# Down projection of a SwiGLU FFN as seven half-block products in three passes, with its pieces added to the residual in DRAM

## The chip, the cores and the metric

One Trainium2 chip, all 8 NeuronCores of it, each running the same program on its own half of one of four sequences. There is no traffic between the cores. The metric is the device time of the slowest core in microseconds, lower is better.

## The reference

One decoder block on x of 4 x 2048 x 2048 f32: a token-mixing layer (sparse attention with an indexer, and a chunked gated MLP, merged and projected) and then the channel mixer. Only the last two lines matter here:

```python
x = x + merged @ w_out[l]
h = _rmsnorm(x, norm2_g[l])
x = x + (jax.nn.silu(h @ w_ffn_gate[l]) * (h @ w_ffn_up[l])) @ w_ffn_down[l]
```

D_MODEL is 2048 and D_FF is 5632. Each core computes 1024 tokens of the FFN.

## The kernel before

A planner (`make_order`, with `plan_rest` and `plan_ffn` for the part at hand) writes one list of steps, `o.steps`. Each engine walks this same list and takes the kinds of step that are its own, so the list is the order of every queue: `tensor_engine` (matmuls), `scalar_engine` and `vector_engine` (PSUM reads, norms, sums), `weight_queue` on POOL (all weight loads, cast from f32 in DRAM to 16 bits in SBUF) and `row_queue` on SP (other transfers). An engine waits in its place for the semaphore counts that a step names.

Weights come in blocks into ring slots; the FFN has four slots. `pump` puts a `wload` into the list as soon as the block in the next slot has had its last use (`todo` counts the uses). So a load is issued when the block two places ahead of it in its kind is done.

The FFN runs over the 22 blocks of 256 columns of D_FF (index f2), in four passes of 6, 6, 6 and 4 (`PASSES`). In a pass, gate and up of each f2 (both j) are computed as seven products of half blocks each, in the order P1, P6, P2, P7, P5, P4, P3 (`SLOTS`), eight matmuls of 128x128 by 512 columns for each (L1354). The split is of the 2048 input features, of the 256 columns and of the 1024 tokens in halves; the sums of token halves (`tdiff`, into `hd`) and of weight quarters (`wsum`) are made on DVE, the partial results are read from PSUM (`gu` steps) by DVE and ACT. Only the first block, f2 = 0, is computed plainly. The product of silu(gate) and up goes to `aT`, in bf16, 12 chunks of 128 features by 1024 tokens.

Then the pass projects down: for each of 4 blocks of 512 output columns (dblk) and each slice of up to eight chunks of features, eight token tiles tt, each into its PSUM bank tt, one matmul of 128x128 by 512 columns for each chunk (L1367). After the last slice DVE adds the bank to the residual `x1[tt]` in SBUF (L2007). `x1` is 8 tiles of 128 x 2048 f32 and stays in SBUF through the FFN. In the last pass SP stores each finished piece to `y_own` (L2130). Ahead of the FFN the output projection finishes the token tiles one by one (`o` steps, L1332 on PE, L1906 on DVE), and `xnorm`, `xscale` (L1686) and transposes follow for each.

At a seam from gate and up to down, the first down matmul waits for the last product of the pass (L2000 writes `aT`). At the seam back, the first product waits for a bank that L2007 has read.

Of the kernel before, what the change touches and what calls it, by code (L numbers as in the profile page):

```python
# [35 lines left out]
PASSES = [6, 6, 6, 4]  # L36
# [753 lines left out]
def plan_rest(o, bl):  # L790
# [74 lines left out]
    f2s = [range(sum(PASSES[:i]), sum(PASSES[:i + 1])) for i in range(4)]  # L865
    o.first_ffn = len(o.blocks)
    gu, dn = {}, {}
    for fp in range(4):
# [34 lines left out]
def plan_ffn(o, f2s, gu, dn):  # L903
# [7 lines left out]
    def after(f2, prod, j, nxt):  # L911
# [13 lines left out]
        elif prod == 'P2':  # L925
            out('silu11' if j == 0 else 'a11')
        elif prod == 'P7':
            out('u3')
        elif prod == 'P5':
            out('c22')  # L930
            if j == 0:
                out('silu22')
            else:
                out('a22')
                if nxt is not None:
                    wsum(nxt, 0, 's1')
        elif prod == 'P4':
# [9 lines left out]
        elif prod == 'P3':  # L947
# [5 lines left out]
            else:  # L953
                out('a12')

# [3 lines left out]
    for fp in range(4):  # L959
        for f2 in f2s[fp]:  # L960
# [3 lines left out]
            bank = {}  # L964
            for prod in SLOTS:
                for j in range(2):
# [21 lines left out]
                    after(f2, prod, j, nxt)  # L988
                    o.used(blk, u.n)
        o.at['ffn_a', fp] = 4 * f2s[fp][-1]  # L990
        nch = 2 * PASSES[fp]
        for dblk in range(4):
            for f0 in range(0, nch, 8):
                blk = dn[fp, dblk, f0]
                nf = min(8, nch - f0)
                last = f0 + nf == nch
                for tt in range(8):
                    o.use(blk)
                    u = Unit('down', o.n, tt, o.bank_open[tt], blk, (fp, dblk, f0, nf, tt, last), 0, o.cnt['down'], nf)
                    o.n += 1  # L1000
                    o.add('down', u=u)
                    if last:
                        o.opens(tt, 'down')
                    o.used(blk, u.n)
                    if fp < 3 and dblk == 3 and last and tt == 3:
                        for j in range(2):
                            for what in ('s1', 's2'):
                                wsum(f2s[fp + 1][0], j, what)
# [14 lines left out]
class Waits:  # L1023
# [15 lines left out]
    ['cbf', 'gb', 'csm', 'tbl', 'oh', 'cneg', 'mw', 'kdup', 'wsp_in', 'sgu_in', 'y']  # L1039
# [10 lines left out]

    + ['nsq', 'ident16', 'tdiff', 's1', 's2', 's3', 's4', 'p1', 'u2', 'u3', 'c22', 'c21', 'c12', 'silu', 'amul']
# [3 lines left out]
def build(ncores=8):  # L1055
# [3 lines left out]
    ffn_first = {f2: sum(PASSES[:i]) for i in range(4) for f2 in range(sum(PASSES[:i]), sum(PASSES[:i + 1]))}  # L1059
# [34 lines left out]
    with ExitStack() as es:  # L1094
# [97 lines left out]
        aT = R(127.5, 24 * KB, BF16, "p (f t) -> p f t", f=12)  # L1192
        sg = [R(off, 2 * KB, F32) for off in (91.5, 93.5, 175.5, 177.5)]
        hd = {i: R(off, 8 * KB, F16, "p (c t) -> p c t", c=8) for i, off in ((1, 159.5), (2, 167.5), (4, 151.5))}
# [14 lines left out]
        def product(f2, j, prod, blk):  # L1209
# [3 lines left out]
                    'P5': (s1, hd[1]), 'P6': (s2, hd[2]), 'P7': (w21, hd[3])}[prod]  # L1213

# [52 lines left out]
        def tensor_engine(e):  # L1267
# [54 lines left out]
            for w in W:  # L1322
# [35 lines left out]
                elif kind == 'down':  # L1358
                    fp, dblk, f0, nf, tt, last = u.p
                    if u.free[1]:  # L1360
                        q.wait_ge(H[u.free[0]], u.free[1])
                    q.wait_ge(H['w%d' % o.slot_of[u.blk]], o.landed[u.blk])
                    q.wait_ge(H['u'], 4)
                    q.wait_ge(H['amul'], o.at['ffn_a', fp])
                    slot = WIDE[o.slot_of[u.blk]]
                    for c in range(nf):
                        ins = e.matmul(psb[tt], aT[:, f0 + c, tt * 128:(tt + 1) * 128], slot[:, c, :],  # L1367
                                       start=(f0 + c == 0), stop=(last and c == nf - 1))
# [118 lines left out]
        def scalar_engine(e):  # L1487
# [9 lines left out]
            for w in W:  # L1497
# [135 lines left out]
                elif kind == 'out' and u.kind == 'g':  # L1633
                    f2, cc, n = u.p
                    q.wait_ge(H['mm'], u.n + 1)
                    e.activation(out=sg[cc * 2 + n], in_=psb[u.bank], func=AF.Silu).then_inc(SEM['g'])
                elif kind == 'gu':
# [28 lines left out]
        def vector_engine(e):  # L1666
# [9 lines left out]
            for w in W:  # L1676
# [237 lines left out]
                elif kind == 'tdiff':  # L1914
                    i = p[0]
                    if i < 4:
# [4 lines left out]
                        q.wait_ge(H['mm'], o.at['o_done'])  # L1921
# [80 lines left out]
                elif kind == 'down':  # L2002
                    fp, dblk, f0, nf, tt, last = u.p
                    if last:
                        x = x1[tt][:, 512 * dblk:512 * dblk + 512]
                        q.wait_ge(H['mm'], u.n + 1)
                        e.tensor_tensor(out=x, in0=x, in1=psb[tt], op=ALU.add).then_inc(SEM['down'])  # L2007


        def weight_queue(e):  # L2010
            q = Waits(e)
            for w in W:
# [9 lines left out]
                elif kind == 'wload':  # L2022
# [8 lines left out]
                    ring = RING16F[s] if b.w in ('w_gate', 'w_up') else RINGF[s]  # L2031
                    for c0 in range(0, b.K, 8):
# [4 lines left out]
                                        SEM['w%d' % s], 16)  # L2037


        def row_queue(e):  # L2040
            q = Waits(e)
            for w in W:
# [82 lines left out]
                elif kind == 'down':  # L2125
                    fp, dblk, f0, nf, tt, last = u.p
                    if fp == 3 and last:
                        c0 = 512 * dblk
                        q.wait_ge(H['down'], u.k + 1)
                        e.dma_start(out=y_own[tt * 128:(tt + 1) * 128, c0:c0 + 512],  # L2130
                                    in_=x1[tt][:, c0:c0 + 512]).then_inc(SEM['y'], 16)
            q.wait_ge(H['y'], 16 * 32)
# [125 lines left out]
```

## Time and profile before

| | |
|---|---|
| median of 3 runs | 2035.74 us (2033.6 to 2409.58) |
| profiled execution | 2040.98 us, span of its slowest core 2039.2 us |
| spans of the 8 cores | 2019.4 to 2039.2 us |
| PE busy / DVE / ACT / POOL | 97% / 49% / 31% / 7% of the span |
| four stretches of down projection | 1332.6 to 2035.7 us, 1408 matmuls, 304.5 us |

The profile is one execution on the slowest core. Its groups are by line, engine, operation and shape; a matmul's own duration (379 ns for 512 columns) is longer than the distance between two of them, since they are pipelined, so that time for each is the group's busy time over its count. "idle before" is the time that an engine stood still ahead of the group, with what ended it. The DMA share is the mean busy share of the core's 16 DMA engines, and MB counts what is written, so that a weight load reads twice that in f32.

### The profile page before, as it was taken

To read this page: it belongs to the slowest core of one execution; us is meant where nothing else is said; L and a number is where in the kernel's file an instruction comes from. 1 tells how busy PE (TensorE), PEld (TensorE's weight loads), DVE (VectorE), ACT (ScalarE), POOL (GpSimd) and SP (SyncE) were. 2 spreads that over 40 slices of the span, in tenths; PEclk is the share of its full clock that TensorE was granted. 3 is DMA by queue.
4 is the path that set the end of the run, shared out by engine and by line. 5 is a ranking of instruction groups with operands and counts; after the bars stand their busy time and mean duration, and the time that the engine had idled before them with its cause. 6 is when DMAs were issued, how large, how long until landed. Compare 5 with 4: busy or idle time off the path is not lost.

```text
span 2039.2 us, 32551 instructions; the slowest of 8 cores (2019.4 to 2039.2 us)
## 1 busy us (share of the span) xinstructions
PE 1968.5 (97%) x11766; PEld 1033.4 (51%) x11766; DVE 1005.9 (49%) x1779; ACT 634.0 (31%) x1127; POOL 132.9 (7%) x254
## 2 busy tenths in 40 slices
PE   4999999999899999999999999999999999999999
PEld 3895443334444555764458854444444444444444
DVE  2532212678777886016542465523554355523553
ACT  3643564878676654240000521100111001100110
POOL 0010001010000000000000000000000000000000
PEclk9999999999999999999999999999999999999999
DMA  8660338775343455842998344345443454335345
GB/s 210 189 114 8 58 79 146 99 104 84 84 110 93 112 130 139 210 85 46 247 230 211 65 83 83 73 84 92 81 85 63 85 93 92 73 70 103 67 88 180
DMA packets 77787, 221.61 MB, mean 109 GB/s; under 512 B 15232, under 2 KB 17920, under 8 KB 73280
## 3 DMA queue, kind: packets, MB, share of 16 engines
q0 software_dynamic: 36000, 137.37, 39.7%
q1 hardware_dynamic: 41632, 82.16, 12.4%
q8 instruction: 99, 1.62, 0.3%
q14 instruction: 56, 0.46, 0.1%
HBM read 328.27 MB, written 29.88 MB: 176 GB/s over the span
## 4 chain that ended last, share of the span: by engine, by line
PE 89%; DMA 5%; DVE 2%; ACT 2%; issue 1%; POOL 0%; ACTq 0%; DVEq 0%; SPq 0%; POOLq 0%
PE ps L1332 41%; PE ps L1354 25%; PE ps L1367 15%; PE ps L1418 2%; DMA arena<-w_in 2%; PE ps L1463 2%; PE ps L1449 1%; DMA gscr<-arena 1%; PE ps L1430 1%; PE ps L1390 1%; DMA arena<-w_out 1%; DVE arena L1686 1%; PE ps L1375 1%; ACT arena L1504 1%; DMA arena<-x_perm 1%
## 5 line engine op out<-in xcount | busy, mean ns | idle before, releaser
L1332 PE MATMUL ps<-arena 128*128 128x512 bf16 (+3 forms) x5568 | 991.4, 333 | 10.8 <-DMA arena<-w_in 4.7
L1332 PEld LDWEIGHTS ps<-arena 128*128 128x128 bf16 (+2 forms) x5568 | 533.0, 99 | 370.0 <-issue 45.5
L1354 PE MATMUL ps<-arena 128*128 128x512 f16 x2352 | 510.1, 380 | 5.5 <-DVE arena L2007 4.4
L1354 PEld LDWEIGHTS ps<-arena 128*128 128x128 f16 x2352 | 230.3, 98 | 285.1 <-issue 9.3
L1367 PE MATMUL ps<-arena 128*128 128x512 bf16 x1408 | 304.5, 379 | 7.2 <-DVE arena L2000 7.2
L1367 PEld LDWEIGHTS ps<-arena 128*128 128x128 bf16 x1408 | 137.5, 98 | 174.3 <-issue 9.1
L2007 DVE TENSOR_TENSOR arena<-arena,ps 128x512 f32<-128x512 f32 x128 | 87.2, 687 | 218.2 <-PE ps L1367 218.2
L1791 DVE TENSOR_SCALAR_CACHE_REDUCE arena<-arena 128x2048 bf16<-128x2048 f32 (+6 forms) x112 | 172.6, 1541 | 5.2
L1566 ACT ACTIVATE arena<-ps,arena 128x512 bf16<-128x512 f32 (+1 forms) x272 | 159.4, 660 | 33.9 <-PE ps L1418 32.3
L1650 ACT ACTIVATE arena<-ps 128x512 f32<-128x512 f32 x42 | 25.1, 597 | 328.4 <-PE ps L1354 328.4
L1663 ACT ACTIVATE arena<-arena 128x512 f32<-128x512 f32 x63 | 39.7, 630 | 272.7 <-DVE arena L1977 150.6
L1586 ACT ACTIVATE arena<-ps,arena 128x512 bf16<-128x512 f32 (+1 forms) x160 | 96.0, 655 | 45.5 <-PE ps L1449 44.0
L2035 POOL DMA_DIRECT2D arena<-w_in x96 | 51.3, 542 | 821.1 <-PE ps L1332 744.5
L1730 DVE SCALAR_TENSOR_TENSOR arena<-ps,arena 128x512 bf16<-128x512 f32 (+1 forms) x52 | 39.0, 750 | 113.7 <-ACT arena L1547 113.6
L1686 DVE SCALAR_TENSOR_TENSOR arena<-arena 128x2048 bf16<-128x2048 f32 (+1 forms) x24 | 56.3, 2347 | 33.4 <-DMA arena<-c_g1b 11.4
L1504 ACT ACTIVATE arena<-arena 128x1536 bf16<-128x1536 f32 x8 | 11.9, 1484 | 188.9 <-DVE arena L1906 188.2
L1906 DVE SCALAR_TENSOR_TENSOR arena<-ps,arena 128x256 f32<-128x256 f32 x64 | 26.5, 423 | 70.6 <-PE ps L1332 70.6
L1418 PE MATMUL ps<-arena 64*128 64x512 bf16 (+1 forms) x304 | 53.9, 375 | 6.9 <-ACT arena L1586 4.8
L1968 DVE TENSOR_TENSOR arena<-arena,ps 128x512 f32<-128x512 f32 x42 | 28.9, 688 | 62.5 <-PE ps L1354 62.4
L1828 DVE TENSOR_TENSOR arena<-arena 128x512 bf16<-128x512 bf16 (+2 forms) x128 | 43.8, 359 | 31.2 <-ACT arena L1586 26.5
L1463 PE MATMUL ps<-arena 128*128 128x129 bf16 x576 | 52.1, 222 | 5.9 <-DVE arena L1828 5.1
L1390 PE MATMUL ps<-arena 128*128 128x128 bf16 (+1 forms) x384 | 27.5, 228 | 28.9 <-DVE arena L1686 28.9
(133 smaller groups left out, 1280.9 us busy)
## 6 DMA issues: line engine op xcount, KB each, us to landing
arena<-w_in POOLq DMA_DIRECT2D x96, 512.0 KB, 9.5
arena<-w_gate POOLq DMA_DIRECT2D x44, 512.0 KB, 6.9
arena<-w_up POOLq DMA_DIRECT2D x44, 512.0 KB, 9.0
arena<-x_perm SPq DMA_DIRECT2D x16, 1024.0 KB, 6.7
gscr<-arena SPq DMA_DIRECT2D x64, 256.0 KB, 3.4
arena<-gscr SPq DMA_DIRECT2D x64, 256.0 KB, 7.7
arena<-w_down POOLq DMA_DIRECT2D x16, 1024.0 KB, 7.7
arena<-x_perm SPq DMA_DIRECT2D x32, 256.0 KB, 15.8
```

Source lines behind the costliest of these rows:

```text
L1332: ins = e.matmul(out, lhs(c), rhs(c), start=(c == 0), stop=(c == u.mms - 1))
L1354: ins = e.matmul(psb[u.bank], lhs[:, c, :], rhs[:, c, :], start=(first and c == 0), stop=(c == 7), skip_group_check=not first)
L1367: ins = e.matmul(psb[tt], aT[:, f0 + c, tt * 128:(tt + 1) * 128], slot[:, c, :], start=(f0 + c == 0), stop=(last and c == nf - 1))
L1390: ins = e.transpose(pv[:, c * 128:(c + 1) * 128], xn[:, c0:c0 + 128], ident if m < 16 else ident16)
L1418: ins = e.matmul(psb[w.bank[i]][:, 0:wc], qiT[k // 4][64 * a:64 * a + 64, 8 * (k % 4) + g, :], kiT2[64 * a:64 * a + 64, c0:c0 + wc], start ...
L1463: ins = e.matmul(psb[w.bank][:, hh * 130:hh * 130 + 129], PT[w.n % 3][:, (j - g0) * 128:(j - g0 + 1) * 128], V[:, j, h, 0:129], start=(j = ...
L1566: e.activation(out=Rt[slots[i]][:, 0:wc], in_=psb[w.bank[i]][:, 0:wc], func=AF.Relu, scale=absw[:, x:x + 1]).then_inc(SEM['relu_a'])
L1586: e.activation(out=PT[w.n % 3][:, 0:wg], in_=psb[w.bank][:, 0:wg], func=AF.Exp, scale=SCALE, bias=csm[:, 4 + h:5 + h]).then_inc(SEM['ex'])
L1686: e.scalar_tensor_tensor(out=xn, in0=xb, scalar=sc[:, 2:3], in1=GB, op0=ALU.mult, op1=ALU.mult).then_inc(SEM['n_xn'])
L1791: link(e.tensor_scalar(out=hits[:, 0:Sk], in0=acc[k % 2][:, 0:Sk], scalar1=cMid, scalar2=None, op0=ALU.is_ge, op1=ALU.add, accum_out=cCnt))
L2007: e.tensor_tensor(out=x, in0=x, in1=psb[tt], op=ALU.add).then_inc(SEM['down'])
L2035: e.dma_start(out=ring[:, c0 * b.ncols:(c0 + n) * b.ncols], in_=weights[b.w][b.tile, :, r0 * b.ncols:(r0 + n) * b.ncols]).then_inc(SEM['w% ...
```

## The change

`PASSES` becomes 8, 7, 7. The down projection of a pass splits its features (even and odd chunks), its 512 output columns (256 and 256) and its 1024 tokens (two halves of 512) in two each. A `qd` is one of four pairs of 128-token tiles, one from each half. For each dblk and qd seven products of 8 (7) matmuls of 128x128 by 256 columns are computed in the order of `SLOTS`, for qd 0 and 1 alternately and then for 2 and 3. Their sums come from `asum` (activation sums, four for each f2, kept in `asum` and partly over `aT`), and from `wdsum` (weight sums, four for each dblk in two halves each), both on DVE, in f16; `aT` and the down weights are f16 now. Each product's bank is read by ACT (p1, c11) or DVE (u2, u3, c22, c21, c12) into the four 1 KB buffers `ub[qd]`.

The residual no longer stays in SBUF. As each token tile leaves the output projection, SP stores it to `y_own` (`x1_store`), and the space of `x1` is given to `hd`, `asum` and `ub`. Each finished piece of 128 x 256 f32 is added to `y_own` by an accumulating DMA on POOL's queue (`dacc`), 192 in all, which waits for the stores, for its read and for the four earlier pieces of its qd. `x1`'s adds (L2007) and the final stores (L2130) are gone. A down weight block now has 28 uses, all of which end with its dblk.

The diff, cut to its core:

```diff
-PASSES = [6, 6, 6, 4]
+PASSES = [8, 7, 7]
...
-        d.add(0, lambda tt=tt: n2(tt))
+        d.add(0, lambda tt=tt: (n2(tt), o.add('x1_store', tt, o.cnt['o'])))
...
-                o.todo[dn[fp, dblk, f0]] = 8
+                o.todo[dn[fp, dblk, f0]] = 28
...
+    def asums(f2):
+        o.add('asum', f2)
...
         elif prod == 'P2':
             out('silu11' if j == 0 else 'a11')
+            if j == 1 and f2 - 1 in f2s[fp]:
+                asums(f2 - 1)
...
+                else:
+                    o.add('wdsum', fp, 0, 1)
...
+                if nxt is None:
+                    asums(f2)
+                    o.add('wdsum', fp, 0, 2)
...
+            if f2 == f2s[fp][0]:
+                o.turn = 0
...
         for dblk in range(4):
-            for f0 in range(0, nch, 8):
...
+            blks = (dn[fp, dblk, 0], dn[fp, dblk, 8])
+            for pair in ((0, 1), (2, 3)):
+                bank = {}
+                for prod in SLOTS:
+                    for qd in pair:
...
+                        acc = {'P2': 'P1', 'P7': 'P6', 'P4': 'P6', 'P3': 'P5'}.get(prod)
+                        if acc is None:
+                            b = bank[prod, qd] = o.take()
+                            free = o.bank_open[b]
...
+                        o.add('dprod', u=u)
...
+                        o.add('dread', fp, dblk, qd, read, i)
+                        if read[0] == 'c':
+                            o.add('dacc', fp, dblk, qd, read, i)
+                        if pair[0] == 0 and (prod, qd) == ('P1', 1):
+                            o.add('wdsum', fp, dblk, 3)
+                        if pair[0] == 0 and (prod, qd) == ('P2', 1):
+                            o.add('wdsum', fp, dblk, 4)
+                        if pair[0] == 2 and (prod, qd) == ('P5', 3):
+                            if dblk < 3:
+                                o.add('wdsum', fp, dblk + 1, 1)
+                            elif fp < 2:
+                                wsum(f2s[fp + 1][0], 0, 's1')
+                                wsum(f2s[fp + 1][0], 1, 's1')
+                        if pair[0] == 2 and (prod, qd) == ('P4', 3):
+                            if dblk < 3:
+                                o.add('wdsum', fp, dblk + 1, 2)
...
-        hd = {i: R(off, 8 * KB, F16, "p (c t) -> p c t", c=8) for i, off in ((1, 159.5), (2, 167.5), (4, 151.5))}
+        hd = {i: R(off, 8 * KB, F16, "p (c t) -> p c t", c=8) for i, off in ((1, 43), (2, 51), (4, 59))}
+        asum = {i: R(off, 8 * KB, F16, "p (l t) -> p l t", l=8) for i, off in ((1, 67), (2, 75), (4, 27))}
+        wds = {i: R(159.5 + 4 * n, 4 * KB, F16, "p (l n) -> p l n", l=8) for n, i in enumerate((1, 2, 4))}
+        ub = [[R(off + j, 1 * KB, F32) for j in range(4)] for off in (35, 39, 83, 87)]
...
+            return {'P1': (aT[:, 2 * l, t0], w11[:, i]), 'P2': (aT[:, 2 * l + 1, t0], w21[:, i]),
+                    'P3': (asum[4][:, l, t0], w22[:, i]), 'P4': (aT[:, 2 * l + 1, t1], wds[4][:, l]),
+                    'P5': (asum[1][:, l, t0], wds[1][:, l]), 'P6': (asum[2][:, l, t0], wds[2][:, l]),
+                    'P7': (aT[:, 2 * l, t1], w12[:, i])}[prod]
...
+                    if prod == 'P6':
+                        q.wait_ge(H['as'], 4 * f2 + 2)
+                        q.wait_ge(H['dt2'], 2 * (4 * fp + dblk) + 2)
...
+                    for l in range(u.mms):
+                        if prod in ('P1', 'P2'):
...
+                            q.wait_ge(H['amul'], 4 * (sum(PASSES[:fp]) + l))
+                        lhs, rhs = down_product(qd, prod, l, u.blk)
+                        ins = e.matmul(psb[u.bank][:, 0:256], lhs, rhs, start=(first and l == 0),
+                                       stop=(l == u.mms - 1), skip_group_check=not first)
...
-                        q.wait_ge(H['mm'], o.at['o_done'])
+                        q.wait_ge(H['xsta'], 48)
+                        q.wait_ge(H['n_xn'], 24)
...
+                elif kind == 'dacc':
+                    fp, dblk, qd, what, i = p
+                    row, col = int(what[1]) - 1, int(what[2]) - 1
+                    tt, c0 = qd + 4 * row, 512 * dblk + 256 * col
+                    part = ub[qd][{'c11': 3, 'c12': 1, 'c21': 0, 'c22': 2}[what]]
+                    q.wait_ge(H['xsta'], 48)
+                    q.wait_ge(H['xstb'], 80)
+                    q.wait_ge(H['us%d' % qd], 64 * (4 * fp + dblk))
+                    q.wait_ge(H['d_' + what], i + 1)
+                    e.dma_start(out=y_own[tt * 128:(tt + 1) * 128, c0:c0 + 256], in_=part,
+                                accum_op=ALU.add).then_inc(SEM['us%d' % qd], 16)
```

## Rows read from the trace of the kernel before

**Rows 1.** The page: span, busy time by engine, chain that ended last.
```profile
span 2039.2 us, 32551 instructions; the slowest of 8 cores (2019.4 to 2039.2 us)
PE 1968.5 (97%) x11766; PEld 1033.4 (51%) x11766; DVE 1005.9 (49%) x1779; ACT 634.0 (31%) x1127; POOL 132.9 (7%) x254
PE 89%; DMA 5%; DVE 2%; ACT 2%; issue 1%; POOL 0%; ACTq 0%; DVEq 0%; SPq 0%; POOLq 0%
```
**Rows 2.** Timeline of PE: start, length, line, shape, count, idle before.
```profile
1153.22 3.66 PE L1332 MATMUL ps<-arena 128*128 128x256 bf16 x32
...
1213.24 117.57 PE L1354 MATMUL ps<-arena 128*128 128x512 f16 x544 [1.16 <-DVE arena L1951]
1332.62 83.04 PE L1367 MATMUL ps<-arena 128*128 128x512 bf16 x384 [1.81 <-DVE arena L2000]
...
1980.31 55.41 PE L1367 MATMUL ps<-arena 128*128 128x512 bf16 x256 [1.81 <-DVE arena L2000]
```
**Rows 3.** Table by stage: output projection, first gate and up, first down.
```profile
core 7: us, PE busy (x) PEld busy (x) DVE busy (x) ACT busy (x) POOL busy (x), PEclk, DMA share, GB/s
1070.00:1130.00 60.00, 60.00 (x552) 53.77 (x551) 14.44 (x34) 0.00 (x0) 5.06 (x10) 1.00 0.77 184
1213.24:1330.80 117.56, 117.56 (x544) 53.10 (x544) 68.75 (x106) 17.21 (x28) 7.91 (x15) 1.00 0.38 73
1332.60:1415.60 83.00, 82.98 (x384) 37.50 (x384) 21.64 (x32) 0.00 (x0) 5.28 (x10) 1.00 0.48 88
```
**Rows 4.** Waits of PE from 1200 us on: total, times, longest.
```profile
PE ps L1367 <- DVE arena L2000: 7.2, 4, 1.8
PE ps L1354 <- DVE arena L2007: 4.4, 2, 2.2
PE ps L1354 <- DVE arena L1951: 1.2, 1, 1.2
```
**Rows 5.** Groups by line and shape, matmuls: busy us, mean ns, idle before.
```profile
L1367 PE MATMUL ps<-arena 128*128 128x512 bf16 x1408 | 304.5, 379 | 7.2 <-DVE arena L2000 7.2
L1332 PE MATMUL ps<-arena 128*128 128x256 bf16 x2560 | 288.8, 275 | 5.8 <-DMA arena<-w_in 2.6 <-DMA arena<-w_out 2.3 <-DVE arena L1692 0.9
L1367 PEld LDWEIGHTS ps<-arena 128*128 128x128 bf16 x1408 | 137.5, 98 | 174.3 <-issue 9.1
```
**Rows 6.** Groups by line and shape, the other engines.
```profile
L1828 DVE TENSOR_TENSOR arena<-arena 128x512 bf16<-128x512 bf16 x72 | 29.5, 422 | 17.7 <-ACT arena L1586 14.9 <-DVE arena L1794 2.2
L1946 DVE TENSOR_TENSOR arena<-arena 128x1024 f16<-128x1024 f16 x42 | 28.8, 685 | 0.0
L1906 DVE SCALAR_TENSOR_TENSOR arena<-ps,arena 128x256 f32<-128x256 f32 x64 | 26.5, 423 | 70.6 <-PE ps L1332 70.6
L2035 POOL DMA_DIRECT2D arena<-w_up x44 | 23.2, 533 | 54.4 <-PE ps L1367 35.1 <-PE ps L1354 8.7 <-PE ps L1332 8.0
L1601 ACT ACTIVATE arena<-ps 128x256 bf16<-128x256 f32 x48 | 18.3, 383 | 59.0 <-PE ps L1332 59.0
```
**Rows 7.** Timeline of DVE at a start of down and at its end.
```profile
1330.99 0.69 DVE L1987 TENSOR_TENSOR arena<-arena,ps 128x512 f32<-128x512 f32 x1 [1.04 <-PE ps L1354]
1331.78 0.69 DVE L2000 TENSOR_TENSOR arena<-arena 128x512 bf16<-128x512 f32 x1
...
1415.11 0.69 DVE L1951 TENSOR_TENSOR arena<-arena 128x1024 f16<-128x1024 f16 x1
1415.71 2.47 DVE L2007 TENSOR_TENSOR arena<-arena,ps 128x512 f32<-128x512 f32 x4
```
**Rows 8.** Table of the stretches behind the two returns with a stall.
```profile
1417.85:1421.30 3.45, 3.45 (x11) 1.31 (x12) 1.54 (x3) 0.60 (x1) 0.00 (x0) 0.67 0.94 173
1881.65:1885.10 3.45, 3.44 (x16) 1.57 (x17) 1.55 (x3) 0.60 (x1) 0.00 (x0) 1.00 0.92 175
```
**Rows 9.** Timeline of DVE, last tiles of the output projection and tdiff.
```profile
1178.72 2.35 DVE L1686 SCALAR_TENSOR_TENSOR arena<-arena 128x2048 f16<-128x2048 f32 x1 [1.33 <-ACT arena L1518]
...
1183.72 2.35 DVE L1686 SCALAR_TENSOR_TENSOR arena<-arena 128x2048 f16<-128x2048 f32 x1 [1.72 <-ACT arena L1518]
...
1186.59 0.68 DVE L1922 TENSOR_TENSOR arena<-arena 128x1024 f16<-128x1024 f16 x1
```
**Rows 10.** Timeline of the end.
```profile
2033.84 1.89 PE L1367 MATMUL ps<-arena 128*128 128x512 bf16 x8
...
2035.84 0.69 DVE L2007 TENSOR_TENSOR arena<-arena,ps 128x512 f32<-128x512 f32 x1 [0.69 <-PE ps L1367]
```
**Rows 11.** DMA view: first down stretch (83.0 us), then 1980 to 2040.
```profile
DMA  9990000599393000058949300000999897000099
q0 software_dynamic: 1589, 7.23, 47.8%
...
q1 hardware_dynamic: 4608, 8.39, 39.3%
y_own<-arena SPq DMA_DIRECT2D x32, 256.0 KB, 2.8
```

More of the change, by code:

```diff
@@ L909, in wsum, with after @@
         o.add('wsum', f2, j, what)
-    def after(f2, prod, j, nxt):
+    def asums(f2):
+        o.add('asum', f2)
+    def after(f2, prod, j, nxt, fp):
         def out(what):
@@ L958, in plan_ffn @@
             wsum(1, j, what)
-    for fp in range(4):
+    for fp in range(3):
         for f2 in f2s[fp]:
@@ L1049 @@
        'zadd', 'z_out', 'act_chain', 'dve_chain']
+    + ['xsta', 'xstb', 'as', 'dt1', 'dt2', 'dt3', 'dt4', 'd_p1', 'd_u2', 'd_u3', 'd_c11', 'd_c22', 'd_c21', 'd_c12']
+    + ['us%d' % i for i in range(4)]
     + ['nsq', 'ident16', 'tdiff', 's1', 's2', 's3', 's4', 'p1', 'u2', 'u3', 'c22', 'c21', 'c12', 'silu', 'amul']
@@ L1058, in build @@
     W = o.steps
-    ffn_first = {f2: sum(PASSES[:i]) for i in range(4) for f2 in range(sum(PASSES[:i]), sum(PASSES[:i + 1]))}
+    ffn_first = {f2: sum(PASSES[:i]) for i in range(3) for f2 in range(sum(PASSES[:i]), sum(PASSES[:i + 1]))}
+    down_blk = {}
+    for i, b in enumerate(o.blocks):
+        if b.w == 'w_down':
+            fp = max(n for n in range(3) if 256 * sum(PASSES[:n]) <= b.row0)
+            down_blk[fp, b.tile, b.row0 // 128 - 2 * sum(PASSES[:fp])] = i
     ffn_blk = {(f2, j): i for i, b in enumerate(o.blocks) for j, w in enumerate(('w_gate', 'w_up'))
@@ L1636, in scalar_engine @@
                     e.activation(out=sg[cc * 2 + n], in_=psb[u.bank], func=AF.Silu).then_inc(SEM['g'])
+                elif kind == 'dread' and p[3] in ('p1', 'c11'):
+                    fp, dblk, qd, what, i = p
+                    n, b = o.at['dprod', i, 'P1' if what == 'p1' else 'P2']
+                    q.wait_ge(H['mm'], n + 1)
+                    q.wait_ge(H['xstb'], 80)
+                    q.wait_ge(H['n_xn'], 24)
+                    q.wait_ge(H['us%d' % qd], 64 * (4 * fp + dblk))
+                    if what == 'p1':
+                        e.activation(out=ub[qd][0], in_=psb[b][:, 0:256], func=AF.Copy).then_inc(SEM['d_p1'])
+                    else:
+                        e.activation(out=ub[qd][3], in_=psb[b][:, 0:256], func=AF.Copy).then_inc(SEM['d_c11'])
                 elif kind == 'gu':
@@ L2030, in weight_queue @@
                         q.wait_ge(H['pb'], 32)
-                    ring = RING16F[s] if b.w in ('w_gate', 'w_up') else RINGF[s]
+                    ring = RING16F[s] if b.w in ('w_gate', 'w_up', 'w_down') else RINGF[s]
                     for c0 in range(0, b.K, 8):
@@ L2124, in row_queue @@
                                         SEM['x1%s%d' % ('a' if tt < 6 else 'b', c4)], 16)
[L2125 to L2132, printed above, removed]
+                elif kind == 'x1_store':
+                    tt, done = p
+                    q.wait_ge(H['o'], done)
+                    e.dma_start(out=y_own[tt * 128:(tt + 1) * 128, :], in_=x1[tt]).then_inc(
+                        SEM['xsta' if tt < 3 else 'xstb'], 16)
         with nc.Block() as block:
```

161 lines of the change are left out of this document (125 added, 36 removed).

## The prediction

> **What bounds the kernel now.** I read the page first. PE is busy 97% of the span and carries 89% of the chain that ended last; DVE (49%), ACT (31%) and POOL (7%) lie beside it [rows 1]. So a matmul removed is worth its time, as long as nothing else becomes late. Then the timeline of PE: the FFN is four stretches of gate and up products (L1354) with four stretches of down projection (L1367) behind them, and PE stands still only at the seams [rows 2]. The table by stage says that the granted clock is 1.00 in the down stretches, that DVE works 21.6 of 83 us there, and that the DMA engines are half busy (0.48) [rows 3]. The waits of PE name the seams: 7.2 us in four waits of 1.8 us at the starts of down, 4.4 us in two of 2.2 us at returns to gate and up, 1.2 us at the first [rows 4].
>
> **Removed: matmuls.** Before: 44 chunks x 4 column blocks x 8 token tiles = 1408 matmuls of 512 columns, 304.5 us, 216 ns each [rows 5]. After: for each of 22 chunk pairs, 4 column blocks and 4 row pairs, seven matmuls of 256 columns: 2464. Half the columns is not half the time by itself, since the weight load is still 98 ns [rows 5] and now comes once per 256 columns. The nearest rows are the 256-column projections. Over all 2560 they show 112.8 ns each (288.8 us), but that holds stretches at a low clock. In 60 us of the output projection at clock 1.00, 552 of them fill the stretch: 108.7 ns [rows 3]. There PEld is busy 53.8 of 60 us and PE never waits for it, so it is covered, with some 10 ns to spare. I take 108.7: 2464 x 0.1087 = 267.8 us, a gain of **36.7 us**. At 112.8 it would be 277.9 and a gain of 26.6; that is one bound.
>
> **Added on DVE.** One column block takes 14 products x 2 pairs x 8 matmuls x 0.1087 = 24.3 us in the first pass (21.3 in the other two, with 7). In it DVE does 20 PSUM reads of 128x256, near the 423 ns of L1906, and eight weight sums of 128x1024 f16 (six of them or fewer elements later), near 685 ns [rows 6]: 8.5 + 5.5 = 14 of 24.3 us. The 128 residual adds of 0.69 us go. ACT takes 8 copies at 383 ns, 3 us. Both are hidden by PE. Within the block the order gives each read room: P4 of a quarter starts three products after its u3 read, and wds[2] is ready 0.6 us after P4 of the last quarter, while P6 starts 1.7 us into the next block. The four asum operations for each f2 (4 x 0.42 at the most [rows 6]) lie under 21.7 us of gate and up products, in which DVE is 58% busy (68.75 of 117.6 us) [rows 3]: nothing.
>
> **Seams.** At a start of down, the last product ends at 1330.81; c12 and a12 follow on DVE, and PE resumes 1.81 us later [rows 2, 7]. After the change P1 runs all but its last chunk in that time, which leaves 1.05 us; then P1 of the second quarter covers until 2.8 us. But P6 needs four dependent sums (4 x 0.42) and the two wds[2] halves (2 x 0.69), all queued behind a12: ready at 5.1 us. So a second stall of 2.3 us: 3.35 x 3 = 10.1 us against 7.2 before, **+2.9**. At returns to gate and up the two stalls of 2.19 come from the last residual adds behind four wsum [rows 7]. There are now two returns, each with c12 of the last quarters behind s1 and s2, about 1.1 us each: 2.2 for 4.4, **-2.2**. After one stall of 2.19 us the clock stood at 0.67 over the next 3.4 us, and after the other not (1.00) [rows 8]: a drop costs 1.7 us. I count one for each longer stall of the new starts, less the one of now: **+3.4**.
>
> **Stores and tail.** The eight x1 stores go out while tile after tile is finished, about 5 us apart; tdiff starts at 1186.6, some 30 us after the third tile was complete at 1156.9 [rows 2], and n_xn 24 is done by DVE itself ahead of tdiff [rows 9]: nothing. At the end, the last matmul is followed by 0.69 us of DVE and a plain store, 3.5 us to the end of the span [rows 1, 10]. Now there are a read (0.42), a POOL issue (0.53) [rows 6] and an accumulating DMA that reads before it writes: **+2**.
>
> **The unknown: 192 accumulating DMAs.** Each adds 128 rows of 1 KB (0.131 MB) to y_own from the POOL queue, which carries the weights too. They move off SP and off DVE. Behind a dacc that waits for its read, or for the four earlier pieces of its quarter, stand the later dacc and the wload of the block after next; late weights hold wdsum on DVE, behind which the reads stand, and PE waits for those. POOL's own issue is 18 x 0.53 = 9.5 us of 21 to 24. No row shows an accumulate, so its price p on the 16 DMA engines is bounded by plain traffic. Stores of 2 KB rows: 8.39 MB at 39.3% of 60 us, 2.81 us per MB, 0.37 us for a piece. Casting weight loads: 7.23 MB at 47.8% of 83 us, 5.5 us per MB written, 2.75 per MB read, so 0.36 us for a stream of a piece [rows 11]. Below: one stream, 0.37. Above: both sources read and twice handed on, four streams, 1.47. Between them I take both sources through the read side, 0.74, and a tenth for the shorter rows: **0.82 us**.
>
> What fits? Weight loads inside a pass at 5.5 us per MB: 46.0, 41.8 and 30.3 us (the last pass fetches nothing ahead). A quarter's c12 may land some 15 us (13 in later passes) after it is read, as P2 of the same quarter comes 19 products after the P3. So 64 pieces have 97.4 + 15 - 46.0 = 66.4, 85.2 + 13 - 41.8 = 56.4 and, at the end of the kernel without that slack, 54.9 us: 1.04, 0.88 and 0.86 us each. At 0.82 they fit by a hair; I add **3 us** for pieces and weights that collide. At 1.1 the passes lack 4, 14 and 15.5 us, at 1.47 27.7, 37.7 and 39.2 us.
>
> A rule of the Trainium skill bears on p. "Collectives: The Full Stack", section "Why ReduceScatter is half of AllGather", says that a DMA add pays for reading two sources, not for adding, and so moves half of a copy. By the stores' row that is 2 x 0.37 = 0.74 us for each piece and the collision term is gone; by my own value it stays. No run here shows it.
>
> **Sum.** -36.7 + 2.9 - 2.2 + 3.4 + 2 + 3 = -27.6. The profiled execution took 2041.0 us (span 2039.2), so it becomes 2013; it stands 5.2 above the median, so the median goes to **2008** us, 1.4% faster.
>
> **Rivals.**
> 1. *The accumulates become the bound* (ends slower). The place is the landing of a quarter's four pieces, for which ACT's p1 copy waits, and then P2. It begins at p = 0.86. At 1.1 it gives 2005 + 34 = 2039, at 1.3 about 2077 (slower from there on), at 1.47 2005 + 105 = 2110. For it: the fit is tight, and the DMA share in down must double from 0.48. Against it: loads of this queue run at a share of 0.9 to 1.0 without trouble [rows 8, 11].
> 2. *The accumulates go one by one.* If each had to land before the next starts, at the 2.8 us of a plain store [rows 11], 64 take 179 us and with the weights the three passes lack 113, 123 and 124 us: 2365. Against it: 32 stores of 2.8 us went out in 55 us, so landings overlap there. "DMA: Bandwidth & Descriptors", section "Anatomy of one DMA", of the Trainium skill gives each DMA a fixed 2 us and speaks against pieces this small; paid one after another that would be 2.3 us for each, an estimate, and about 2270 us in all. The landings that overlap here contradict the serial reading.
> 3. *Weight loads show.* With 98 ns of load per 108.7 ns of columns, the waits ahead of each seventh or eighth matmul could stop the load from running ahead: 112.8 ns or more, 2018 us. Against: the output projection has such waits every 16 [rows 3].
> 4. *No stall at the seams is new and the clock never falls*: 2008 - 2.9 - 3.4 - 3 - 2 = 1997; with fewer of the old ones too, 1993.
>
> **Chances.** Forecast with its neighbours (2000 to 2015) 0.48; rival 3, 0.08; rival 1 up to 2077, 0.18; rival 1 above it 0.17 and rival 2 0.03; rival 4 0.06. A measurement of this kernel tells about 2% from no change: faster is below 1995, slower above 2076.5. Rival 4 reaches below 1995 with about 0.04, and I give faster 0.05, slower 0.22 (0.20 and the weights that come late under a full queue), same 0.73. The range is 1996 to 2100; the forecast's own is 2000 to 2015.
>
> **What would show it.** Right: L1367's successor at 268 us, idle ahead of PE in down about 10 us, DMA share in the down stretches 0.9 to 1.0 with no wait of ACT or PE on it. Wrong: PE or ACT waiting for y_own DMAs, a share of 1.0 with passes longer than 100 us (rival 1), low share with long landings (rival 2), more than 110 ns for each matmul (rival 3), a clock below 0.99 in down.

## The result, and the profile after

The changed kernel is slower by 1.6%: the ratio of its time to that of before is 1.0158 (interval 1.0124 to 1.0193), which is 2067 us by the median of before, 2035.3. The forecast was 2008 us, 1.4% faster; 2067 lies inside the range, on the other side of no change and on the side of rival 1. Some executions of either kernel run with one die at a lower clock, and the ratios leave these out, so the plain medians (2171 us here) are not to be compared. The ratio rests on two executions of the changed kernel, 2079.1 and 2055.9 us, that is 2.1% and 1.0% above 2035.3: the direction is sure, the size less so.

In the profiled execution the slowest core (5, 2077.4 us) had a granted clock of 0.88 over 163 us of one gate and up stretch, the second. So I read core 7, whose span was 2052.0 us; the same core took 2039.2 before. That difference of 12.8 us is too small, as core 7 came to the long run of gate and up products at the FFN's start earlier this time, at 1203.66 for 1213.24 us [rows 2]:

```profile
1203.66 136.57 PE L1421 MATMUL ps<-arena 128*128 128x512 f16 x632 [1.16 <-DVE arena L2046]
```

From there to the end of the span core 7 took 848.3 us for 826.0. Over the eight cores this part took 836.0 to 872.6 us, where it had taken 824.3 to 828.9: every core lost, and they differ much more than before. The table by stage, with the columns of [rows 3], for the second gate and up stretch and the three down stretches:

```profile
core 7: us, PE busy (x) PEld busy (x) DVE busy (x) ACT busy (x) POOL busy (x), PEclk, DMA share, GB/s
1369.42:1485.80 116.38, 103.86 (x897) 88.95 (x895) 52.77 (x113) 12.31 (x33) 56.62 (x69) 0.96 1.03 131
1489.33:1658.30 168.97, 168.97 (x776) 76.28 (x777) 104.42 (x174) 25.14 (x41) 15.65 (x29) 0.99 0.50 93
1660.23:1765.65 105.42, 91.71 (x785) 78.25 (x783) 50.67 (x113) 12.31 (x33) 57.13 (x69) 0.94 1.08 140
1940.23:2041.70 101.47, 89.99 (x785) 77.61 (x783) 51.33 (x115) 12.21 (x33) 55.97 (x67) 0.97 1.06 132
```

The columns PEclk and DMA share tell it. Where [rows 3] had a DMA share of 0.48 and a clock of 1.00 in down, there is now 1.03 to 1.08 and 0.94 to 0.97, and PE is idle for 11 to 14 us of each stretch. In gate and up PE is busy throughout, as before. The waits of PE from 1340 us on, as in [rows 4]:

```profile
PE ps L1450 <- ACT arena L1728: 13.2, 6, 3.4
PE ps L1450 <- DVE arena L2136: 10.3, 8, 1.8
PE ps L1450 <- DMA arena<-w_down: 9.2, 4, 5.0
PE ps L1421 <- DVE arena L2166: 7.3, 2, 3.7
PE ps L1450 <- DVE arena L2095: 3.3, 3, 1.2
```

These and a short one are 44.6 us, where before there were 11.6 from the first down stretch on. L1728 is ACT's copy of p1, L2136 the wds[2] sum, L2166 the c12 read, L2095 the product a12. Other cores lose the time in other places: on core 0 the w_down waits are 18.3 us and the returns 18.0, on core 6 0.8 and 6.6. Behind the first line stands a landing, that of a quarter's earlier pieces. ACT's waits on the same core, and the DMA view of the second down stretch:

```profile
ACT arena L1728 <- PE ps L1450: 117.9, 35, 7.5
...
ACT arena L1728 <- DMA y_own<-arena: 87.5, 11, 17.3
```

```profile
q0 software_dynamic: 9190, 14.67, 107.4%
...
y_own<-arena POOLq DMA_DIRECT2D x60, 128.0 KB, 13.0
arena<-w_down POOLq DMA_DIRECT2D x3, 768.0 KB, 20.0
...
arena<-w_up POOLq DMA_DIRECT2D x2, 512.0 KB, 20.8
```

An add takes 13 us from issue to landing, and a weight block 15 to 21, where a weight block took 7.5 or less before. How late weights reach PE is seen on DVE, ahead of the fourth column block of the first pass:

```profile
1458.50 0.69 DVE L2133 TENSOR_TENSOR arena<-arena 128x1024 f16<-128x1024 f16 x1 [6.42 <-DMA arena<-w_down]
1459.11 0.75 DVE L2163 TENSOR_TENSOR arena<-arena,ps 128x256 f32<-128x256 f32 x2
```

The sum wds[1] of the next block (L2133) waits 6.4 us for its weights, and the reads of c21 (L2163), which PE's banks and POOL's next issues need, stand behind it in DVE's queue.

Groups of the whole kernel, as in [rows 5] and [rows 6]:

```profile
L1450 PE MATMUL ps<-arena 128*128 128x256 f16 x2464 | 285.6, 279 | 37.6 <-ACT arena L1728 13.2 <-DVE arena L2136 10.3 <-DMA arena<-w_down 9.2
...
L2206 POOL DMA_DIRECT2D y_own<-arena x192 | 166.6, 1025 | 156.0 <-ACT arena L1730 78.8 <-DVE arena L2160 39.7 <-DVE arena L2163 35.0
```

### The profile page after: what moved, and what is told of

The parts are those of the page before. It is cut to its first block, busy times and chain, and to the rows that moved or that the text cites. A ratio compares the mean times of both kernels' runs of the same rounds, so it can differ in the third digit from the quotient of the medians.

```text
span 2077.4 us, 36277 instructions; the slowest of 8 cores (2034.5 to 2077.4 us)
## 1 busy us (share of the span) xinstructions
PE 1977.2 (95%) x12822; PEld 1152.1 (55%) x12822; DVE 1099.4 (53%) x2075; ACT 672.5 (32%) x1223; POOL 298.0 (14%) x442
## 3 DMA queue, kind: packets, MB, share of 16 engines
q0 software_dynamic: 63072, 162.55, 50.9%
q1 hardware_dynamic: 38176, 82.16, 11.8%
## 4 chain that ended last, share of the span: by engine, by line
PE 85%; DMA 8%; DVE 2%; issue 2%; ACT 2%; POOL 1%; DVEq 0%; ACTq 0%; POOLq 0%; SPq 0%
PE ps L1399 42%; PE ps L1421 25%; PE ps L1450 9%; DMA y_own<-arena 4%; PE ps L1501 2%; DMA arena<-w_in 2%; PE ps L1546 2%; PE ps L1532 2%; DMA arena<-w_up 1%; PE ps L1513 1%; PE ps L1473 1%; DVE arena L1780 1%; PE ps L1458 1%; DMA arena<-x_perm 1%; ACT arena L1587 1%
## 5 line engine op out<-in xcount | busy, mean ns | idle before, releaser
L1421 PE MATMUL ps<-arena 128*128 128x512 f16 x2352 | 531.1, 391 | 7.9 <-DVE arena L2166 6.8
L1421 PEld LDWEIGHTS ps<-arena 128*128 128x128 f16 x2352 | 235.3, 100 | 303.2 <-issue 79.8
L1450 PE MATMUL ps<-arena 128*128 128x256 f16 x2464 | 296.1, 286 | 32.8 <-ACT arena L1728 16.0
L1450 PEld LDWEIGHTS ps<-arena 128*128 128x128 f16 x2464 | 251.5, 103 | 77.5 <-issue 37.5
L2206 POOL DMA_DIRECT2D y_own<-arena x192 | 166.4, 1020 | 161.3 <-ACT arena L1730 87.3
L1649 ACT ACTIVATE arena<-ps,arena 128x512 bf16<-128x512 f32 (+1 forms) x272 | 160.1, 663 | 32.2 <-PE ps L1501 30.7
L2194 POOL DMA_DIRECT2D arena<-w_gate x44 | 26.2, 664 | 402.9 <-PE ps L1421 267.2
L1728 ACT ACTIVATE arena<-ps 128x256 f32<-128x256 f32 x48 | 18.2, 385 | 203.0 <-PE ps L1450 132.4
L2063 DVE TENSOR_TENSOR arena<-arena,ps 128x512 f32<-128x512 f32 x42 | 28.9, 687 | 69.7 <-PE ps L1421 69.5
```

Source lines behind the costliest of these rows:

```text
L1421: ins = e.matmul(psb[u.bank], lhs[:, c, :], rhs[:, c, :], start=(first and c == 0), stop=(c == 7), skip_group_check=not first)
L1450: ins = e.matmul(psb[u.bank][:, 0:256], lhs, rhs, start=(first and l == 0), stop=(l == u.mms - 1), skip_group_check=not first)
L1649: e.activation(out=Rt[slots[i]][:, 0:wc], in_=psb[w.bank[i]][:, 0:wc], func=AF.Relu, scale=absw[:, x:x + 1]).then_inc(SEM['relu_a'])
L2194: e.dma_start(out=ring[:, c0 * b.ncols:(c0 + n) * b.ncols], in_=weights[b.w][b.tile, :, r0 * b.ncols:(r0 + n) * b.ncols]).then_inc(SEM['w% ...
L2206: e.dma_start(out=y_own[tt * 128:(tt + 1) * 128, c0:c0 + 256], in_=part, accum_op=ALU.add).then_inc(SEM['us%d' % qd], 16)
```

## The experiments

Two theories. A: the adds fill the 16 DMA engines in down. B: POOL's issue (0.87 us for an add) and its in-order queue are the limit. The price of a piece comes from the q0 row of each run: its share of the span, less that of the run without pieces.

**Plain stores from POOL** (`e1_plain_pool`).

```diff
-                    e.dma_start(out=y_own[...], in_=part,
-                                accum_op=ALU.add).then_inc(SEM['us%d' % qd], 16)
+                    e.dma_start(out=y_own[...], in_=part).then_inc(SEM['us%d' % qd], 16)
```

> Leaves out the addition: each of the 192 pieces overwrites its place in y_own by a plain store from the same queue (POOL), same waits, same bytes written. Theory A (the DMA engines are full in the down stretches, because an add costs about 1.26 us of the 16 engines for each piece, where a plain piece costs 0.4 to 0.5): share of the DMA engines in down falls from 1.03-1.08 to about 0.75, the waits of ACT on y_own and of PE on w_down go, down stretches near 102, 90 and 90 us, time about 2015 us, 2.5% below the changed kernel. Theory B (POOL's issue of 0.87 us for each piece and the in-order queue behind it are the limit): an issue costs the same here, so the stretches stay at 116, 105 and 101 us and the time near 2060.

Measured: ratio to before 0.9843 (0.9828 to 0.9859), 2003 us. Its down stretches and its q0 row:

```profile
1374.90:1472.80 97.90, 97.81 (x880) 86.78 (x880) 50.61 (x110) 11.52 (x30) 37.65 (x70) 0.98 0.75 160
1647.50:1733.40 85.90, 85.84 (x770) 76.12 (x770) 48.26 (x110) 11.53 (x30) 37.19 (x69) 0.98 0.79 170
1908.60:1992.80 84.20, 84.18 (x770) 75.26 (x770) 47.06 (x107) 11.53 (x30) 35.64 (x66) 1.00 0.62 151
...
q0 software_dynamic: 44640, 162.55, 43.8%
...
L2206 POOL DMA_DIRECT2D y_own<-arena x192 | 104.1, 543 | 171.6 <-ACT arena L1730 79.6 <-DVE arena L2160 46.8 <-issue 27.5
```

The addition alone costs 3.2% of the kernel. With the same number of bytes written and the same waits, PE never stands still inside down. An issue got shorter too (0.54 us for 0.87), so this run alone does not refute B.

**Plain stores from SP** (`e2_plain_sp`): the `dacc` branch moved to `row_queue`, without `accum_op`.

> As the run with plain stores from POOL, but the stores go out on SP's queue (also leaves out the addition). Theory A: the same time as from POOL, within 5 us, near 2012 us. Theory B: only this run falls, to about 2012, and the one from POOL stays near 2060.

Measured: 0.986 (0.9843 to 0.9876). The queue makes no difference for plain stores, which speaks against B for an issue of 0.54 us. One part differs: from POOL the span ends 9.4 us after the last matmul, from SP 3.5. Its queues:

```profile
q0 software_dynamic: 35424, 137.37, 39.3%
q1 hardware_dynamic: 65824, 107.33, 16.8%
```

**No pieces** (`e3_no_pieces`): no `dacc`; ACT waits for the reads of the earlier quarter.

> Leaves out the 192 piece DMAs altogether, so that y_own holds only the stored residual; matmuls, sums and reads stay. This is the floor of the seven products with their seams. Both theories: nothing in down waits for DMA; 2464 matmuls at 109 ns, seams of 2.8 us at each start, return seams about 1 us; down stretches near 100.5, 88.5 and 88.5 us, time 2005 us, 31 below before. If it were above 2020, the loss would lie in the seams, the clock or DVE and not in the pieces.

Measured: 0.9831 (0.9775 to 0.9887). Its matmuls, its three down stretches behind their starts, its waits at the returns, and its queues:

```profile
L1450 PE MATMUL ps<-arena 128*128 128x256 f16 x2464 | 272.1, 273 | 8.7 <-DVE arena L2139 5.3 <-DVE arena L2098 3.3
...
1374.49 96.23 PE L1450 MATMUL ps<-arena 128*128 128x256 f16 x880 [1.77 <-DVE arena L2139]
...
1645.49 85.86 PE L1450 MATMUL ps<-arena 128*128 128x256 f16 x770 [1.80 <-DVE arena L2139]
...
1906.52 84.22 PE L1450 MATMUL ps<-arena 128*128 128x256 f16 x770 [1.75 <-DVE arena L2139]
...
PE ps L1421 <- DVE arena L2168: 1.9, 2, 1.2
...
q0 software_dynamic: 35424, 137.37, 38.9%
q1 hardware_dynamic: 38176, 82.16, 12.4%
```

This floor locates the whole loss on core 7, 2052.0 against 1991.6 us (both came to the FFN at the same time, 1203.7 and 1203.8). The down stretches are 15.3, 14.7 and 12.4 us longer (116.4, 105.4 and 101.4 against 101.1, 90.7 and 89.0), the two returns 5.3, the stretches of gate and up between them 3.4, the end 9.4: 60.5 us. The part from the FFN's start on took 786.2 to 789.5 us on the eight cores, and 794.6 to 798.0 with plain pieces from POOL.

**What sets the price of an add.** Three runs change how the same bytes go out, or what goes beside them.

`e4_wide`: c11 with c12, and c21 with c22, side by side in SBUF, one DMA with rows of 2 KB.

```diff
-                        if read[0] == 'c':
+                        if read in ('c21', 'c12'):
...
-                    e.dma_start(out=y_own[tt * 128:(tt + 1) * 128, c0:c0 + 256], in_=part,
+                    e.dma_start(out=y_own[tt * 128:(tt + 1) * 128, c0:c0 + 512], in_=part,
```

> c11 and c12 of a quarter (and c21 and c22) lie side by side in SBUF and go out in one accumulating DMA of 128 rows of 2 KB: 96 DMAs for 192, the same bytes. If the price of an add is in its bytes (theory A), 96 x 2.5 us is the same sum, the DMA share in down stays above 1.0 and the time near 2065; the first half of a pair also leaves later, which costs a little. If it is in the number of rows or of DMAs or in POOL's issue (theory B), the price falls by up to half, down stretches to about 105, 93 and 92 us, time near 2025.

`e7_halves`: each piece as two DMAs of 64 rows.

> Each piece goes out as two accumulating DMAs of 64 rows, 384 for 192, the same rows and bytes. Theory A: DMA engine time grows only by the ends of the DMAs, some per cent, time 2065 to 2080. Theory B: POOL has 32 issues for each column block, 28 us at 0.87 us against 21 to 24 us of matmuls, so POOL's issue becomes the limit and the down stretches exceed 120 us each, time above 2100.

`e8_few_weights` leaves out seven eighths of each down weight block:

```diff
-                        n = min(8, b.K - c0)
+                        n = 1 if b.w == 'w_down' else min(8, b.K - c0)
```

> Loads only an eighth of each down weight block (the rest of the slot keeps old values); all adds stay. DMA work of a down stretch falls by about 35 of 40 us of weight loads. Theory A: the adds alone, at 1.26 us x 64 = 81 us at the most, fit under 97 or 85 us; PE's waits for w_down and for ACT's p1 copy vanish, time near 2010. If an add then costs 0.9 us or less of the engines, the weights had also made each add dearer (contention); if 1.2, not. Theory B: POOL's issue stays, so time above 2040.

Measured: 1.0207 (1.0176 to 1.0237), 1.0271 (1.0241 to 1.0301) and 0.9915 (0.9886 to 0.9944). The q0 rows of the changed kernel (slowest core, 2077.4 us), of 96 DMAs (2083.9) and of 384 (2091.0), and POOL in the latter:

```profile
q0 software_dynamic: 63072, 162.55, 50.9%
```

```profile
q0 software_dynamic: 49248, 162.54, 50.0%
```

```profile
q0 software_dynamic: 66144, 162.56, 51.7%
...
L2207 POOL DMA_DIRECT2D y_own<-arena x384 | 337.2, 4268 | 34.8 <-ACT arena L1730 23.8 <-DVE arena L2163 10.4 <-issue 0.4
```

The run without pieces has 38.9% of 1991.6 = 775 us. Over that, a plain piece costs 102 / 192 = 0.53 us of the engines, an add 282 / 192 = 1.47; with 96 DMAs 267 us or 1.39 for each piece, with 384 306 us or 1.59. Each core less the same core of the run without pieces gives 0.48 to 0.56 for a plain piece, 1.29 to 1.49 for an add, 1.28 to 1.41 with 96 DMAs and 1.47 to 1.64 with 384. So it is the bytes that pay in the main: half the rows and DMAs save little or nothing, twice the DMAs cost some 10%.

The adds also go out in more packets: 144 each on q0 (63072 less 35424, over 192), a plain store from POOL 48 (44640 less 35424). That is not the cause, as the plain stores from SP take 144 too (65824 less 38176 on q1) and cost 0.53 us over both queues.

These prices hold what the adds do to the weight loads beside them. A price inside a stretch needs the number of adds that went through in it, as those still under way at its end land in gate and up. The packets between 512 bytes and 2 KB are the rows of the pieces (the kernel before has none in down), 128 for each:

```profile
DMA packets 8786, 15.24 MB, mean 131 GB/s; under 512 B 966, under 2 KB 7494, under 8 KB 8006
...
q0 software_dynamic: 8774, 15.08, 102.4%
```

```profile
DMA packets 9201, 14.81 MB, mean 140 GB/s; under 512 B 1014, under 2 KB 7910, under 8 KB 8806
```

```profile
DMA packets 10090, 14.04 MB, mean 125 GB/s; under 512 B 1120, under 2 KB 9312, under 8 KB 9696
...
q0 software_dynamic: 10080, 13.90, 100.1%
```

These are 51, 54 and 64 adds: the first stretch, the second (106 us, with the q0 row of 107.4% above) and the third up to the end of the kernel (112 us). With the weights at 5.5 us per MB [rows 11] an add costs (116.4 x 1.024 - 46.2) / 51 = 1.43, then 1.34 and 1.28 us. Counted so, the three stretches of the eight cores give 1.23 to 1.55. Core 6, with 1.23 to 1.27, is the one with the shortest FFN part (836.0 us); core 0, with 1.55, 1.55 and 1.31, has 865.9. So the price differs between cores that run the same program.

With 384 DMAs POOL is full, 337 us for down stretches of 115.9, 112.4 and 111.0 us. The time, 2090 us by its ratio, lies between what A and B expected (up to 2080, over 2100). With 96 DMAs POOL's issues of adds take 83.5 us in place of 166.6, and the time does not fall. So POOL's issue is not what limits the changed kernel, though it costs something when doubled.

With an eighth of the down weights, PE waits for nothing inside down, and in its last stretch (90.6 us) the queue reads:

```profile
DMA packets 9374, 8.67 MB, mean 96 GB/s; under 512 B 1037, under 2 KB 9364, under 8 KB 9364
...
q0 software_dynamic: 9364, 8.53, 90.7%
...
y_own<-arena POOLq DMA_DIRECT2D x62, 128.0 KB, 4.8
```

82.2 us for 65 pieces of 128 rows, of which five are the small weight loads (3.6 us at 5.5 us per MB): 1.3 us for an add. The adds fit alone (A), and they are as dear without the weights: the core's own weight traffic is not what makes them so. The run is still at 0.9915 and not at the floor. On its slowest core the end is 10.5 us for 0.9, and the returns wait 12.0 us for 1.9: DVE stands 6.4 us on w_up, which lands 20 us after its issue behind adds, with L2166 behind it.

```profile
1746.36 0.69 DVE L2041 TENSOR_TENSOR arena<-arena 128x1024 f16<-128x1024 f16 x1 [6.37 <-DMA arena<-w_up]
...
1749.51 10.73 PE L1421 MATMUL ps<-arena 128*128 128x512 f16 x37 [7.65 <-DVE arena L2166]
```

**Down weights in f16** (`e6_f16_down`): cast to DRAM early, loaded on SP in down.

```diff
+                elif kind == 'wcast':
+                    ...
+                        e.dma_start(out=wd16[...], in_=w_down[...]).then_inc(SEM['wc'], 16)
```

> The down weights are cast once to f16 in DRAM (44 DMAs on POOL between the w_in loads) and loaded in down without a cast on SP's queue: half the bytes read for them in down, and no place behind the adds. Everything else is the changed kernel. Theory A: weight loads in a down stretch fall from about 11 to 5.5 us for each column block, so the engines have 64 x 1.26 + 16 to 28 us = 97 to 108 us of work for 98 to 112 us; stalls fall from 12 to 16 us for each pass to about 3, the waits for w_down vanish, time 2020 to 2030 if the casts hide. Theory B: no change, near 2065.

Measured: 1.0592 (1.056 to 1.0625), a miss. The casts did not hide: PE waits 85.9 us for w_in where they were put. The down stretches, read by themselves, are 105.0, 97.5 and 100.1 us, so 11, 8 and 1 us shorter than in the changed kernel; no wait for w_down is left, but

```profile
PE ps L1458 <- ACT arena L1736: 16.9, 7, 5.1
```

remains, the landings of the adds. Half the weight bytes, on another queue, are not enough. The waits at the returns, 16.2 us here, did not shrink either.

**Adding late.** `e5_late_add`: passes 0 and 1 store plainly to a scratch tensor on SP; 16 DMAs of 128 rows of 4 KB add it to y_own during the next gate and up.

```diff
+                elif kind == 'yadd':
+                    ...
+                    e.dma_start(out=y_own[r0:r0 + 128, c0:c0 + 1024], in_=yscr[fp, r0:r0 + 128, c0:c0 + 1024],
+                                accum_op=ALU.add).then_inc(SEM['ya'], 16)
```

> Passes 0 and 1 store their pieces plainly (SP) to a scratch tensor in DRAM; 16 accumulating DMAs for each pass (128 rows of 4 KB) add it to y_own from POOL during the next gate and up stretch, where the DMA engines are half idle. The last pass is as in the changed kernel. Theory A: the first two down stretches fall to the floor (about 100 and 89 us from 116 and 105), the last stays near 101, gate and up stretches do not grow (their DMA share goes from 0.50 to about 0.85): about 2065 - 30 = 2035 us. Theory B gives the same for the first two, so this run tests whether the adds hide elsewhere; if adds cost 1.26 us for 0.131 MB also there, they take 81 us of a 170 us stretch and the weights come late in gate and up, with waits on w_gate or w_up.

Measured: 1.0063 (1.0045 to 1.0082), 1% less than the changed kernel. The first two down stretches fall near the floor (102.8 and 92.8 us), but gate and up grows, with PE waiting

```profile
PE ps L1425 <- DMA arena<-w_up: 19.6, 6, 5.2
```

and its first grown stretch (180 us) has q0 at

```profile
q0 software_dynamic: 6048, 22.81, 94.6%
...
y_own<-yscr POOLq DMA_DIRECT2D x16, 512.0 KB, 31.8
```

170 us for 14.4 MB of weights (79 us) and 16 adds: 5.7 us each, 1.42 for the bytes of a piece. From DRAM with 4 KB rows an add is as dear as from SBUF with 1 KB rows.

`e9_spread_add`: the adds stand behind the weight loads, spread over seven f2; `e10_spread_778`: also `PASSES = [7, 7, 8]`.

> As the run with late adds, but the 16 adds of a pass are spread over its seven f2 blocks (3, 2, 2, 3, 2, 2, 2), each group behind the weight loads just issued and not ahead of them. If the waits for w_up in that run came from the order in the queue (theory Q), they vanish (19.6 us), time about 2047 - 25 = 2022. If the DMA engines are simply full there too (theory A: 81 us of weights and 92 us of adds for 170 us of products), the waits move to the end of the stretch and half of them stay, time 2035 to 2045.

> The run with adds spread over gate and up (ratio 1.000 to before), with passes of 7, 7 and 8. Only the last pass still adds directly; with 8 chunk pairs it has 97 us of products over its 64 adds in place of 85, so of the waits left there (11.6 us on ACT, 3.0 on w_down and part of the clock) about half should go: 6 to 8 us less, ratio 0.996. If the adds slow down by as much as they get room, as the runs with half of the adds late suggest, nothing is gained: ratio 1.000 or more.

Measured: 1.0003 (0.9979 to 1.0027) and 0.998 (0.9952 to 1.0007). The waits for w_up fell from 19.6 to 10.3 us, so about half of them came from the order in the queue. That the rest comes from full engines fits what was expected of theory A (2035 to 2045 us; 2036 by the ratio), but is not shown by itself. The last is 1.8% faster than the changed kernel and cannot be told from the kernel before. No version with the seven products and correct sums beat it beyond the uncertainty.

`e12_half_late` and `e13_half_late_778`: only the pieces of qd 2 and 3 go the late way.

> Passes 0 and 1: the pieces of qd 0 and 1 are added directly from POOL in down, those of qd 2 and 3 are stored plainly by SP to a scratch tensor and added in 8 DMAs during the next gate and up stretch, one or two for each f2. Last pass unchanged. Theory A (a budget of engine time: 1.25 us for a direct add, 0.53 for a plain piece, 5.8 for a late add of 0.52 MB): down needs 32 x 1.25 + 32 x 0.53 + 42 to 46 = 99 to 103 us for 98 to 112, gate and up 81 + 46 = 127 us for 170: both fit, stalls of passes 0 and 1 fall from 35 to about 6 us, the last stays: about 2067 - 29 = 2038 less the smaller half of the tail, so 2030 to 2040.

> The same with passes of 7, 7 and 8, so that the last pass, where all pieces are added directly and nothing hides them, has 97 us of products in place of 85. Theory A: its lack falls from 80 + 30 - 85 = 25 to 80 + 35 - 97 = 18 us, so some 6 us below the run with 8, 7 and 7, near 2028; this would beat both kernels by a little.

Measured: 1.0231 (1.0195 to 1.0268) and 1.0183 (1.0103 to 1.0262), both misses. The first is slower than the changed kernel, the second not to be told from it. What speaks against a fixed price are the rows of the second down stretch from 1686 to 1745 us:

```profile
DMA packets 5100, 7.86 MB, mean 133 GB/s; under 512 B 560, under 2 KB 4583, under 8 KB 4839
...
q0 software_dynamic: 2878, 5.75, 89.5%
q1 hardware_dynamic: 2215, 2.02, 14.8%
```

The packets are those of 31.4 pieces, 15.4 of them plain (2.02 MB on q1), so 16 adds. 52.8 us on q0 for them and for 3.65 MB of weights (20.1 us) leaves 2.0 us for an add while the plain stores run beside; the first two stretches of all eight cores, counted so, give 1.7 to 2.2. Half the adds filled the engines nearly as all of them had. A budget with one price for an add does not hold, and what makes it move was not found.

## Why the prediction was wrong

**The failed step** is "I take both sources through the read side, 0.74, and a tenth for the shorter rows: 0.82 us", the price p of an accumulating DMA. It measured 1.28 to 1.43 inside down on core 7 (1.23 to 1.55 on the eight cores) and 1.47 over the kernel; the upper bound of 1.47 was the better number. No row stood behind the choice between the bounds, nor behind the tenth. With it fell "at 0.82 they fit by a hair" and the 3 us for collisions. The capacity by the prediction was 0.86 to 1.04 us for a piece. At 1.3 its own rule lacks 17, 27 and 28 us, 72 in all, and 2077; at the three measured prices 25, 29 and 27, some 2087. Measured were 15.3 + 14.7 + 12.4 in down and 5.3 at the returns, and part of 9.4 at the end. The rule's weight terms were right: 46.0, 41.8 and 30.3 us predicted, 46.2, 41.8 and 30.3 by these counts. So rival 1 happened, in its place (the landing for which ACT's p1 copy waits) and with its sign, and cheaper than its rule.

The rule weighed there, in the Trainium skill's "Collectives: The Full Stack", section "Why ReduceScatter is half of AllGather", that an add costs its second source only and so twice a copy, gave 0.74 us from the stores' row. Here plain and adding DMAs of the same bytes stand at 0.53 and 1.28 to 1.47 us, a factor of 2.4 to 2.8 and not 2; the measurement decides.

**The matmuls**: 267.8 us predicted; 272.1 in the run without pieces, 109.4 ns each where the clock was full. In the changed kernel they took 285.6, with a clock of 0.94 to 0.97. Rival 3 is out.

**Seams**: 1.05 and 2.3 us predicted at a start of down; 1.04 and 1.76 in the first pass, 1.15 and 1.75 later, 8.6 us for 10.1. The returns are 1.9 us without adds for 2.2 predicted, and 7.3 with them; there DVE's queue stood behind a late w_up. The prediction named this way to lose time, for the down weights, but did not price it.

**Clock**: a drop was counted for each start. In the changed kernel the clock on core 7 fell after the first start and not after the other two, and it fell behind many of the new waits (0.64 to 0.75 over the next 6 us at 1737.0, 1745.5, 1989.2 and 2021.5). Of the 60 us on core 7, 34 are waits (44.6 less 10.5 in the run without pieces) and about 9 the end. The other 17 are matmuls that took longer, 13.5 in down and 3.3 in gate and up, which fits the lowered clock. This was not in the sum of rival 1.

**Tail**: +2 us predicted, 10.4 us measured from the last matmul to the end for 3.5 before, +6.9. With plain pieces from POOL it is 9.4 and from SP 3.5, so this is the way over POOL's queue more than the addition.

**Rival 2** is out: adds overlap. In the run with few weights some 60 adds in 90.6 us took 4.8 us each from issue to landing, three or four at a time.

Without the addition the sum came out: 2008 less the 3 us of collisions is 2005, and the plain pieces gave 2003. From the FFN's start on, the forecast asked for 30.6 us less than 826, and they took 794.6 to 798.0. In part this is luck. On core 0, with plain pieces, the down matmuls gained 30.7 us (273.8 for 304.5) where 33.3 were forecast with the clock drops, and the end cost 5.9 where 2 were; seams and returns came to -1.2 for +0.7, and gate and up to -1.8 for nothing.

## What to carry to other kernels

An accumulating DMA is a cost on the DMA engines, not a free add: before work is moved to it, count bytes times its price (here 1.3 to 1.5 us for 0.131 MB, against 0.53 for a plain store) in the stretch where it must land, beside the weight loads of the same queue. When a price is not in the trace and the margin is some per cent, the forecast belongs between the bounds, and the first run to make is the same kernel without the addition. A saved 12.5% of a stretch's matmuls can be lost in waits of 1 to 5 us, which cost twice, as idle time (34 us here) and in the slower matmuls around them (17). And where the cores reach a stage at different times, compare that stage by itself: whole spans of core 7 showed 12.8 us of a loss of 22.3.

## What was not expected of the hardware

An adding DMA costs POOL 0.87 us to issue (337.2 us for 384, 83.5 for 96), a plain one 0.54. For the adding ones it is the same with 64 or 128 rows and with rows of 1, 2 or 4 KB (27.7 us for the 32 late adds of 4 KB rows). Weight loads issued among the adds took POOL longer too: an issue for w_down lasted 0.88 us on average where it had lasted 0.53.

A stall of under 3 us in two parts was once followed by a low clock: at 1371.4 and 1374.3 us PE had waited 1.04 and 1.76 us, and the granted clock over the next 6.8 us was 0.56, nearly all at 1.2 GHz. At the third start, up to 1945.0, the waits were 1.15 and 1.75 us, and the clock was 1.00 behind them:

```profile
1374.30:1381.10 6.80, 6.78 (x36) 4.88 (x37) 3.13 (x6) 0.55 (x2) 0.43 (x1) 0.56 1.01 190
...
1945.00:1986.00 41.00, 41.00 (x376) 36.75 (x377) 21.77 (x49) 5.38 (x14) 25.48 (x30) 1.00 1.03 125
```

Open: why an add costs 2.4 to 2.8 times a plain piece, why it costs more on one core than on another, whether the neighbouring cores, which add at the same time, have a part in it, and why its price rose when plain stores ran beside. No run left the adds to some of the cores, or had half the adds without the plain stores.
